# Hybrid decoder trunk on one core: in the recurrence, sample tokens inside the seven products, and sample state products with the queries stationary

## The edit

The 576 tokens (512 prompt and 64 sample) go through the seven products together. The two token halves are no longer contiguous: they are the even and the odd groups of 32 columns, so a product's moving operand has 288 columns in nine pieces of 32. `project_rows`, `turn_side` and the copies behind them are gone; one more transpose turns the sample values. For the sample states, the 8 queries of a sequence are stationary (128x8) and the state moves (128 columns), eight matmuls into four row groups of two PSUM areas; ScalarE copies the result (`own_o`, 128x256), and two matmuls with `own_o` stationary and 32 identity columns each moving turn it and add it to the sample output. The three banks change roles from head to head, the values of the last head are turned behind the second product, ScalarE takes the logarithm ahead of its third copy and the square root's exponential one head-phase later, and VectorE builds the next head's first weight sums earlier.

```diff
+        GROUP, NT_HALF = 32, TOK // 2
+        def half(a, which):
+            return a.rearrange("p (g two c) -> p g two c", two=2, c=GROUP)[:, :, which, :]
+        def grouped(a):
+            return a.rearrange("p (g c) -> p g c", c=GROUP)
-        B11, B12 = xT[:, 0:4, 0:SEQ // 2], xT[:, 0:4, SEQ // 2:SEQ]
-        B21, B22 = xT[:, 4:8, 0:SEQ // 2], xT[:, 4:8, SEQ // 2:SEQ]
+        (B11, B12), (B21, B22) = ([xT[:, 4 * k:4 * k + 4, :].rearrange("p k (g two c) -> p k g two c", two=2, c=GROUP)[:, :, :, which, :]
+                                   for which in range(2)] for k in range(2))
...
+        def banks(h):
+            return [bR[(i + 2 * h) % 3] for i in range(3)]
...
             def _(pe):
-                def project_rows(h):
-                    ...
-                    for k in range(KD):
-                        for half in range(2):
-                            last = nc.tensor.matmul(bS[TS * half:TS * half + TS, 0:2 * P], xT[:, k, SEQ:TOK],
-                                                    w[h % 2][:, 2 * half:2 * half + 2, k, :], start=(k == 0), stop=(k == KD - 1))
...
-                def product(left, right, bank, first, beside=None):
+                def product(left, right, bank, first):
                     for k in range(4):
-                        last = nc.tensor.matmul(bank[:, 0:SEQ // 2], left[:, k, :], right[:, k, :], start=(first and k == 0), stop=(k == 3),
-                                                skip_group_check=True)
+                        last = nc.tensor.matmul(grouped(bank[:, 0:NT_HALF]), left[:, k, :], right[:, k, :, :], start=(first and k == 0),
+                                                stop=(k == 3), skip_group_check=True)
...
                     if h >= 1:
-                        pe.wait_ge(added, ADDS * h)
-                    product(A11, B11, bR[0], True)
-                    side()
+                        pe.wait_ge(added, ADDS * (h - 1) + 8)
+                    product(A11, B11, three[0], True)
...
-                    product(S1, T1, bR[2], True)
+                    product(S1, T1, three[2], True)
+                    values_before()
...
-                        own_pairs(h - 1)
-                        product(A11, B11, bR[0], True, lambda k: own_state(h - 1, k))
-                        product(A12, B21, bR[1], True, lambda k: own_state(h - 1, 4 + k))
+                        own_outputs(h - 1)
...
                 def turn_values(h):
...
+                    nc.tensor.transpose(bS[0:TS, P:2 * P], vT[:, SEQ:TOK], ident[:, :]).then_inc(v_done, 1)
-                def turn_side(h):
-                    pe.wait_ge(rows_ready, h + 1)
-                    for j in range(2):
-                        last = nc.tensor.transpose(bS[:, j * P:(j + 1) * P], rows[h % 2][:, j * P:(j + 1) * P], ident[:, :])
-                    last.then_inc(side_done, 1)
...
+                def own_rows(h):                      # called at the end of pairs(h)
+                    ...
+                    for b in range(NB):
+                        u, c = divmod(b, HALF_NB)
+                        last = nc.tensor.matmul(bS[32 * c:32 * c + NT, (2 + u) * P:(3 + u) * P], q_in[h % 2][:, SEQ + b * NT:SEQ + (b + 1) * NT],
+                                                st0[h % 2][:, b, :], start=True, stop=True, skip_group_check=True)
+                    last.then_inc(own_done, 1)
-                def own_state(h, b):
-                    own = nc.tensor.matmul(bS[:, b * NT:(b + 1) * NT], st0[h % 2][:, b, :], q_in[h % 2][:, SEQ + b * NT:SEQ + (b + 1) * NT],
-                                           start=False, stop=True, skip_group_check=True)
...
+                def own_outputs(h):
+                    ...
+                    nc.tensor.matmul(bS[:, 0:TS], sV[:, :], att_s[:, :], start=True, stop=False, skip_group_check=True)
+                    for u in range(2):
+                        last = nc.tensor.matmul(split(bS[:, 32 * u:32 * u + 32], NT), own_o[:, u * P:(u + 1) * P],
+                                                split(ident[:, :], 32)[:, :, 0:NT], start=False, stop=True, skip_group_check=True)
+                    last.then_inc(os_done, 1)
...
             def _(act):
-                        copy(h, 2, vT[:, SEQ // 2:SEQ])
                         act.wait_ge(fg_ready, h + 1)
                         nc.scalar.activation(tmp[:, :], sf[:, :], ACT.Ln).then_inc(log_ready, 1)
+                        copy(h, 2, half(vT[:, :], 1))
...
             def _(dve):
                         sums_of_logs(h)
+                        if h + 1 < HC:
+                            weights_in(h + 1)
+                            sums(h + 1, 0)
```

More of the change, by code:

```diff
@@ L2197, in recurrence, with token_sum, weight_sum @@
         tmp = near
-        T1, T2 = (x.rearrange("p (k t) -> p k t", k=4) for x in spare[0:2])
-        T4 = s.sb("T4", [P, 4, SEQ // 2])
-        SUM = [[s.sb(f"S{i}", [P, 4, P]) for i in (1, 2, 4)],
-               [spare[2][:, 512 * i:512 * i + 512].rearrange("p (k c) -> p k c", k=4) for i in range(2)]
-               + [spare[3][:, 0:512].rearrange("p (k c) -> p k c", k=4)]]
-        vT = spare[3][:, 512:1024]
-        B11, B12 = xT[:, 0:4, 0:SEQ // 2], xT[:, 0:4, SEQ // 2:SEQ]
-        B21, B22 = xT[:, 4:8, 0:SEQ // 2], xT[:, 4:8, SEQ // 2:SEQ]
+        GROUP, NT_HALF = 32, TOK // 2
[3 more added lines that the diff above has]
+            return a.rearrange("p (g c) -> p g c", c=GROUP)
+        def token_sum(a):
+            return a.rearrange("p (k g c) -> p k g c", k=4, c=GROUP)
+        def weight_sum(a):
+            return a.rearrange("p (k c) -> p k c", k=4)
+        early, late = spare[:, 0:2 * D_MODEL], spare[:, 2 * D_MODEL:4 * D_MODEL]
+        T1, T4 = token_sum(early[:, 0:4 * NT_HALF]), token_sum(late[:, 0:4 * NT_HALF])
+        T2 = token_sum(s.sb("T2", [P, 4 * NT_HALF])[:, :])
+        SUM = [[s.sb(f"S{i}", [P, 4, P]) for i in (1, 2, 4)],
+               [weight_sum(x[:, 4 * NT_HALF:4 * NT_HALF + 512]) for x in (early, late)] + [s.sb("S4_second", [P, 4, P])]]
+        vT = s.sb("vT", [P, TOK])
+        (B11, B12), (B21, B22) = ([xT[:, 4 * k:4 * k + 4, :].rearrange("p k (g two c) -> p k g two c", two=2, c=GROUP)[:, :, :, which, :]
+                                   for which in range(2)] for k in range(2))
         q_near, k_near, k_end = (s.sb(n, [P, TOK]) for n in ("q_near", "k_near", "k_end"))
@@ L2220, in recurrence @@
         bS, bA, bU, bO, bX = (s.bank(n) for n in ("bS", "bA", "bU", "bO", "bX"))
-        rows = [s.sb(f"rows{u}", [P, 2 * P]) for u in range(2)]
-        sV = [r[0:TS, 0:P] for r in rows]
-        side = [s.sb(f"side{u}", [P, 3 * TS]) for u in range(2)]
+        sV = s.sb("sV", [P, P])
         V_AT, Q_AT, F_AT, G_AT = range(4)
@@ L2229, in recurrence @@
         stored, moved = s.pool_dma_sem("stored"), s.pool_dma_sem("moved")
-        rows_done, side_done, v_done = (s.sem(n) for n in ("rows_done", "side_done", "v_done"))
+        v_done = s.sem("v_done")
         PRODUCTS, COPIES, ADDS, SUMS = 14, 4, 11, 8
         product_done, copied, added, summed, tokens = (s.sem(n) for n in ("product_done", "copied", "added", "summed", "tokens"))
-        rows_ready, side_read, f_read, q_read, v_read, g_read = (
-            s.sem(n) for n in ("rows_ready", "side_read", "f_read", "q_read", "v_read", "g_read"))
-        sf_ready, q_ready, g_ready = (s.sem(n) for n in ("sf_ready", "q_ready", "g_ready"))
+        f_read, v_read = s.sem("f_read"), s.sem("v_read")
+        q_ready, g_ready = s.sem("q_ready"), s.sem("g_ready")
         fg_ready, k_ready, log_ready, cum_ready = (s.sem(n) for n in ("fg_ready", "k_ready", "log_ready", "cum_ready"))
@@ L2311, in quarters, with forget_and_queries @@
                     return [w[h % 2][:, c, 4 * k:4 * k + 4, :] for c in (c1, c2) for k in range(2)]
-                def product(left, right, bank, first, beside=None):
+                def product(left, right, bank, first):
                     for k in range(4):
-                        last = nc.tensor.matmul(bank[:, 0:SEQ // 2], left[:, k, :], right[:, k, :], start=(first and k == 0), stop=(k == 3),
-                                                skip_group_check=True)
[L2317 to L2322, removed]
+                        last = nc.tensor.matmul(grouped(bank[:, 0:NT_HALF]), left[:, k, :], right[:, k, :, :], start=(first and k == 0),
+                                                stop=(k == 3), skip_group_check=True)
+                    last.then_inc(product_done, 1)
+                def forget_and_queries(h, values_before, pairs_before, updates_before):
                     A11, A12, A21, A22 = quarters(h, 0)
                     S1, S2, S4 = SUM[0]
+                    three = banks(h)
+                    pe.wait_ge(w_ready[h % 2], 64 * (h // 2) + 64)
                     if h >= 1:
-                        pe.wait_ge(added, ADDS * h)
-                    product(A11, B11, bR[0], True)
-                    side()
```

(110 more changed lines are left out.)

76 lines of the change are left out of this document (29 added, 47 removed).

## The computation

```python
def gla(x, w_in, lb, gain, s0):           # per head: dk = dv = 128
    q, f, i, g = split(x @ w_in, 4)       # x is (tokens, 1024), each part (tokens, 128) per head
    q = silu(q)
    f = lb + (1 - lb) * sigmoid(f)        # forget gate
    k, v, logf = 1 - f, i, log(f)
    ...                                   # chunkwise, mathematically:
    S_t = exp(logf_t)[:, None] * S_(t-1) + k_t[:, None] * v_t[None, :]
    o_t = q_t @ S_t                       # S_0 is 0 for the prompt, state_c for each sample sequence
    return rms_norm(o) * gain * silu(g), S_last
```

## The kernel as it stood

| what | value |
|---|---|
| time, median of 3 runs | 2043.93 us |
| time of the profiled execution | 2037.3 us |
| its span | 2035.4 us |
| busy: PE / PEld / DVE / ACT | 1931.5 / 1450.3 / 1058.9 / 771.2 us |
| first and last `project_rows` matmul | 1274.1 us, 1854.5 us |
| DMA queue 1 | 364.57 MB, 55.5% of 16 engines |

### Its profile

The page is one execution under the profiler, slowest core; times in us unless marked ns, Lnnn a source line. Parts: engine busy times, 40 slices in busy tenths (PEclk is TensorE's granted clock), DMA queues, the critical chain, the costliest instruction groups (busy, mean ns, idle before and its releaser), DMA issues. The chain is left out here.

```text
span 2035.4 us, 46825 instructions
## 1 busy us (share of the span) xinstructions
PE 1931.5 (95%) x19210; PEld 1450.3 (71%) x19210; DVE 1058.9 (52%) x2677; ACT 771.2 (38%) x1683; POOL 385.3 (19%) x424
## 2 busy tenths in 40 slices
PE   7999999989997999998889899899999999999998
PEld 7888888866666777876566444688788788778543
DVE  3111131147884444443776332777887887877432
ACT  0010011158873444433577100345545545545300
POOL 5442323335760000001543100000000000000000
PEclk9999999999998999998899999999999999999999
DMA  6233322444248999997565751599998999999730
GB/s 183 93 133 87 89 67 66 84 92 149 62 162 262 380 379 378 382 362 284 209 246 193 202 140 52 155 316 311 324 327 286 313 318 299 308 313 312 237 131 26
DMA packets 222098, 443.41 MB, mean 218 GB/s; under 512 B 60832, under 2 KB 182192, under 8 KB 205248
## 3 DMA queue, kind: packets, MB, share of 16 engines
q1 hardware_dynamic: 214432, 364.57, 55.5%
q0 software_dynamic: 7456, 75.86, 10.1%
HBM read 413.70 MB, written 165.23 MB: 284 GB/s over the span
## 5 line engine op out<-in xcount | busy, mean ns | idle before, releaser
L2315 PE MATMUL three<-x1T,arena 128*128 128x256 f32 x768 | 204.3, 393 | 1.8 <-issue 0.9
L580 POOL TENSOR_TENSOR late<-late 128x512 f32<-128x512 f32 (+2 forms) x76 | 112.2, 1477 | 221.0 <-PE pab_bZ L368 131.0
L2625 POOL TENSOR_TENSOR rec_v_own<-rec_rows,row_own 64x512 f32<-64x512 f32 x16 | 16.6, 1038 | 699.8 <-PE rec_bX L2440 575.7
L2315 PEld LDWEIGHTS three<-x1T,arena 128*128 128x128 f32 x768 | 135.3, 190 | 16.7 <-issue 1.7
L852 ACT ACTIVATE ap_sc<-ap_sc,ap_nmax 128x256 f32<-128x256 f32 (+1 forms) x192 | 106.3, 557 | 1.6 <-DVE ap_nmax L876 1.5
L1477 DVE COPY sa_kT<-sa_bT 128x512 f32<-128x512 f32 x80 | 55.2, 690 | 95.0 <-PE sa_bT L1333 94.9
L876 DVE CUSTOM_DVE_ANT_0 ap_sc<-ap_bS,ap_bias 128x256 f32<-128x256 f32 (+1 forms) x192 | 86.1, 486 | 9.9 <-DMA ap_bias<-in_bias_p 6.3
L911 POOL TENSOR_SCALAR ap_sc<-ap_sc,ap_rden,sgl 128x256 f32<-128x256 f32 (+3 forms) x128 | 76.8, 612 | 40.0 <-DVE ap_rden L884 39.7
L1477 ACT COPY sa_kT<-sa_bT 128x512 f32<-128x512 f32 x80 | 46.9, 587 | 97.1 <-PE sa_bT L1333 96.9
L1496 DVE COPY sa_xT<-sa_bT 128x512 f32<-128x512 f32 x64 | 43.8, 684 | 69.8 <-PE sa_bT L1398 69.5
L453 ACT COPY zs<-pab_bZ 128x128 f32<-128x128 f32 (+2 forms) x22 | 6.4, 292 | 175.1 <-PE pab_bZ L368 175.1
(11 more groups left out here) (519 smaller groups left out, 4551.4 us busy)
## 6 DMA issues: line engine op xcount, KB each, us to landing
out<-in_cache_a_k SPq DMA_DIRECT2D x8, 8160.0 KB, 29.0
out<-in_cache_a_v SPq DMA_DIRECT2D x8, 8160.0 KB, 29.1
arena<-in_cache_a_k SPq DMA_DIRECT2D x40, 1024.0 KB, 8.9
arena<-in_cache_a_v SPq DMA_DIRECT2D x40, 1024.0 KB, 9.2
arena<-in_w_in_c SPq DMA_DIRECT2D x64, 512.0 KB, 6.7
late<-in_w_in_ab SPq DMA_DIRECT2D x128, 64.0 KB, 2.3
late<-in_w_in_ab SPq DMA_DIRECT2D x8, 1024.0 KB, 5.2
ap_bias<-in_bias_p SPq DMA_DIRECT2D x16, 512.0 KB, 3.9
```

The costliest lines, as they stand in the source:

```text
L580: nc.gpsimd.tensor_tensor(to, a, b, op).then_inc(sums, 1)
L2315: last = nc.tensor.matmul(bank[:, 0:SEQ // 2], left[:, k, :], right[:, k, :], start=(first and k == 0), stop=(k == 3), skip_group_check=True)
```

## Expected

TensorE was taken to bound the recurrence: 6.4 us removed less 4.7 added per head nets 1.7, 27 us over sixteen heads, less some 3 us in the first head, so 2020 us was expected, range 2004 to 2038.

## On the chip

The kernel now needs 1.6% less time.

| what | before | changed |
|---|---|---|
| median | 2046.66 us (4 runs) | 2013.62 us (4 runs, 2009.15 to 2019.73) |
| ratio | | 0.9841, 95% interval 0.9806 to 0.9877 |
| profiled execution: time, span | 2037.3, 2035.4 us | 2019.73, 2017.9 us |
| first recurrence matmul | 1274.1 us | 1283.0 us |
| from there to the last head's squares | 638.6 us | 596.5 us |

The change made the kernel 1.6% faster, some 33 us by the medians. The changed kernel's trace also came 9 us later to the recurrence, in stretches that the change does not touch. So the two traces are compared by stretches: 42 us were won in the recurrence and 16 us lost behind it. These make 26 of the 33 us; the other 7 us lie in how executions differ from each other.

What follows compares the result with a forecast made beforehand.

Steps and rivals of the forecast that it cites:

- TensorE bounds the stage: Recurrence, 1500 to 1600 us: TensorE busy 97.97 of 100 us at full clock, so time follows its own work.
- 56 product matmuls with 288 instead of 256 columns, 3.2 us a head: Recurrence products, per head: 32 more columns add 2.9 us by record times, 3.7 by strict proportion; 3.2 taken.
- The prediction's slope between 256 and 512 columns: Recurrence products: a record adds 0.267 us with 256 columns, 0.475 with 512, so 0.052 us more per pair of records.
- The fear that reading nine pieces of 32 columns costs extra: Product matmuls: 0.06 us more on each of 896 adds 54 us, ending near 2072 us; chance of slower 0.06.
- The separate projection, 3.7 us: Recurrence, TensorE work removed per head: 55.1 us over fifteen heads is 3.7 us.
- should mostly go: TensorE's only regular wait, 0.65 us a head at the turn of the values, mostly goes: two products now precede it.
- The two transposes: Recurrence, TensorE work removed per head: 0.4 us; one extra transpose added, 0.2 us.
- The state products, 2.3 us against 1.3: Recurrence, per head: eight state products removed, 2.3 us; eight narrow ones added, about 0.7, and two turning matmuls, 0.6 together.
- The sum for a head, 1.7 us: Recurrence, TensorE per head: 6.4 us removed, 4.7 us added, net gain 1.7 us, 27 us over sixteen heads.
- The first head loses 3 us: Start of recurrence: some 3 us lost, since the separate projection covered VectorE's first sums.
- VectorE has more slack than it seems: Recurrence: 3.6 us a head wait for a logarithm that now comes earlier; adds grow, new waits may cost a few microseconds.
- The cache rows may finish later, under the output projection: Behind the recurrence: DMA near its limit (share 1.00, 318 GB/s), but cache rows may finish later; no cost given.

## Looking back

### Why the prediction was right

The main cause of the 33 us: TensorE bounds the recurrence in both kernels, and a head takes it 35.71 us instead of 38.49. Over the recurrence that is 42 us (596.5 instead of 638.6), and 41.6 us between the two kernels when the cache row copies are left out of both. Of this gain, 16 us were lost again behind the recurrence to late output weights. The prediction said 2020 us with 2004 to 2038; 2013.62 was measured. Its mechanism for the recurrence was right, though the gain there was put too small, and its step on the DMA queue behind the recurrence was wrong.

- **TensorE bounds the stage.** Right. It is busy 100.00 of 100 us now, at the full clock (granted clock 1.00, the 2.4 GHz level).
- **56 product matmuls with 288 instead of 256 columns, 3.2 us a head.** Measured 2.9: a product of four went from 1.73 to 1.94 us, a ratio of 1.12 for 1.125 times the columns. The prediction's slope between 256 and 512 columns gave this 2.9; it was raised towards a proportion of busy times that hold overlapping records. The fear that reading nine pieces of 32 columns costs extra, 54 us in all, is refuted: a product on nine pieces and one on a token sum in one piece both took 1.94 us. (With 54 us more the expected 2020 would have been 2074 and not 2072.)
- **The separate projection, 3.7 us.** Measured 3.67 of work. The wait for the squares' readout behind it, 0.65 us a head, went as well. It was mentioned ("should mostly go"), but left out of the sum: this is the largest term that was missing, 10 us over fifteen heads. The two transposes gave 0.25 us and not 0.4, and the one added cost 0.11 and not 0.2.
- **The state products, 2.3 us against 1.3.** The difference of 1.0 was right, the two prices were not, so this agreement is luck. In place the eight had cost 1.8 us, 0.22 for each 8-column matmul between others, and in the new form they take 0.55 and their turning 0.42, together 0.97; the pair product beside them went from 0.36 to 0.17 us. All of this is 2.16 us against 1.14. With the old form put back alone the head took 36.98 us and the kernel 2022.5 us. That is 1.27 us a head: 0.8 of work, 0.38 in which TensorE waits for VectorE where the narrow products had stood, and 0.1 of spacing. Against the recurrence of 596 us this kernel's took 619 and the one before 639, so each half of the change is worth about half of the gain. The Trainium skill, in "TensorEngine Tiling (Array Packing)", section When to Use Tiling, advises for few moving columns to swap the stationary with the moving operand and to tile the array's columns. By that rule, the trace agrees: eight matmuls with 128 moving columns, four at a time beside each other, take 0.55 us.
- **The sum for a head, 1.7 us.** Measured 2.78. The terms above make 2.6 (3.67 for the projection, 0.68 for the wait in one steady head, 0.14 for the transposes and 1.02 for the states, less 2.94 for the products); the rest is in the spacing of the small matmuls.
- **The first head loses 3 us.** Right in kind, too small: from the first matmul to the first squares it is 75.0 us, 74.5 before, where two later heads win 5.6, so the start costs about 6 us. The first head waits 4.6 us for VectorE's sums and adds where it waited 2.4, and the product behind this wait took 3.87 us at a granted clock of 0.54, near the 1.2 GHz level.
- **VectorE has more slack than it seems.** Right: the wait for the logarithm fell from 17.9 to 2.0 us in 200 us, and VectorE took up 90% without holding TensorE in the steady part.
- **"The cache rows may finish later, under the output projection."** This step failed. The rows may, but the last four output weight rows stood behind them in the same queue. In the kernel before the last of these weights landed 30.9 us after its issue, just as TensorE came to it: the weight load there waited 0.7 us, so nothing was to spare. In the changed kernel the landing took 33.7 us, but the weights were needed 22 us after their issue instead of 32. With heads of 35.7 us (DMA share 1.02, 331 GB/s) the queue is behind: the 8 MB ahead of the weights were issued over 9.38 us instead of 0.59. TensorE stood 13.0 us and then ran its next twelve matmuls 2.6 us slower at a granted clock of 0.82 on average, between the 1.2 and 2.4 GHz levels. With the weights put ahead of the last head's rows, and nothing else changed, the kernel took 1999.28 us, 14 us less (17 us by the ratios to the kernel before on the same chip, 0.9841 and 0.9758). The Trainium skill, in "DMA: Bandwidth & Descriptors", section Queues, rings and completion order, says that on each DMA engine descriptors are taken up in ring order. By that rule, the trace agrees: the weights came 35 us after their issue behind the rows, and the wait for them was gone ahead of them. The same move in the kernel before changed nothing that could be measured (ratio 0.9998, interval 0.9975 to 1.002), as there the weights came as they were needed, with waits of 0 and 2.4 us in its two traces.

So too small a gain (24 us in the sum against 42) and a loss that was not foreseen (16 us) offset each other, and part of the forecast's nearness is luck. Without the loss the time, 1999 us, lies below the range; with the loss and only the gain of the sum it would have been near 2036 us, just inside it.

Open stays what moves the kernel before between 2037 and 2059 us. Its two traces, of 2037.3 and 2040.3 us, show the same period and waits of at most 2.4 us for weights. In the eight traces of all the kernels told of here the recurrence starts between 1274 and 1283 us, though what runs ahead of it is the same, so part of the spread arises there. On one chip the times go with the clock: in 39 executions of this kernel and of it with the last rows moved, the eight below 2041 us had mean granted clocks of 0.981 to 0.984 and the five above 2050 us 0.974 to 0.979. On the other chip seven executions show no such order, and what moves the clock is not shown. Without cache rows the median of the kernel before was 12 us lower than in seven runs with them on the same chip, at nearly the same mean clock (0.980 to 0.981 against 0.978 to 0.981), and no trace shows where.

### What to carry to other kernels

Where an engine bounds a stage, price an instruction by the distance between starts in the order of time, as it stands among its neighbours, and not by its group's busy time, which holds overlaps; and add the regular wait that the change closes to the sum. A stage that gets shorter asks the same bytes of the DMA engines in less time: where their share is already near 1, find the first load behind the stage that queues behind bulk copies, and put it ahead of them. This was worth 14 us here, and nothing that could be measured in the kernel before, where the same weights landed just as they were needed. So look at landing times before the change as well: a load that lands 31 us after its issue and is used 32 us after it has nothing to spare.

### What the runs showed of the hardware

- The issue of a DMA can itself be held up: the same 8 MB copy took 0.59 us to issue 33 us after the 8 MB copy ahead of it, and 9.38 us only 20 us after it. The issuing engine issued nothing else meanwhile, so the four weight loads behind it started at 1865.7, 6 us after the last product, the only thing they had to wait for, had ended (1859.4). That the backlog is what holds it up is not shown by itself, but the four weight loads of a head fit it: at the same place in a head they took 4.37 us to issue in the kernel before, 9.64 us in the changed kernel and 4.28 us in the changed kernel without the cache rows.
- A float32 matmul with 128x128 weights took 1.73 / 4, 0.43 us, with 256 columns and 1.94 / 4, 0.49 us, with 288, or 1.69 ns a column. With 288 columns it was 1.94 us for four whether the columns lay in one piece (1507.18 to 1509.12) or in nine (1509.12 to 1511.06).
- Eight matmuls with 8 columns and 128x128 weights, set singly between large ones, added 0.22 us each; two with 32 columns added 0.21 each ((1527.98 less 1527.56) / 2).
- After 13 us without work the granted clock was 0.82 on average for the next 14 us of matmuls, then 1.00 again; twelve float32 matmuls with 512 columns (24 records) took 13.04 us instead of 10.46. After a wait of 4.64 us in the first head it was 0.54 for the next 3.7 us, after one of 2.43 us in the kernel before it was 1.00.
